# Storing a convolution's last rows through a 32x32 turn, and moving the first page turns and the opening loads

## The chip, the core and the metric

The kernel runs on one core of a Trainium2 chip. The metric is the device time of one execution in microseconds (us); the kernel before was timed three times. Its engines are TensorE (PE; its weight loads are listed as PEld), VectorE (DVE), ScalarE (ACT), GpSimd (POOL) and SyncE (SP), which issues every DMA of this kernel. They run side by side and order themselves by semaphores.

## The reference

One layer of a decoder step for two groups of requests that share weights: a prompt of 512 tokens and 8 sample requests of one token each, whose past of 4096 tokens lies in 32 pages of 128 rows. Cut to what the change touches:

```
h   = rms_norm(x, norm_mix_g)                 # 512 prompt rows and 8 sample rows, 1024 wide
qkv, gz, b, a, q_a, kv_a = split(h @ w_in)    # qkv: 1536 channels
conv = silu(sum(qkv_ext[:, i:i+t] * w[i] for i in range(4)))    # qkv_ext: 3 earlier rows, then qkv
p_conv = qkv_ext[:, 512:]                     # output: the last 3 rows of the prompt, 3 x 1536
s_conv = qkv_ext[:, 1:]                       # output: per sample 2 old rows and the new row of qkv
y_mla  = softmax(mask(q_nope k_nope^T + q_pe k_pe^T)) v         # prompt attention, 4 heads, causal
# samples: for each of 32 pages: c_blk (128 x 256), k_nope = rms_norm(c_blk @ w_kv_b keys), online softmax
x = x + concat(y_gdn, y_mla) @ w_mix_out;  x = x + mem_attend(...);  x = x + swiglu(...)
```

## The kernel before

The kernel is a chain of blocks; at the end of each, all engines (SP too) meet at a barrier. Two times `recycle()` follows: it clears the semaphores and has one more barrier. The blocks that matter here:

1. **Opening** (`norm_transpose("mix", ...)`, loads in `stage1_loads`). SP issues x tile 0, the whole constant table `con` (128 x 1392, 696 KB, the identity in its first 128 columns), the gain `g_mix` as a column of single elements, x tiles 1 to 3, the 8 sample rows, and the first projection weights. ACT squares and sums each tile (L294) and makes its 1/rms; DVE finishes that (L318 to L320), scales the tile (L323), PE turns it 128x128 by 128x128 (L339), DVE takes the turned tile times the gain (L312). DVE and PE wait at the block's start for the table and the gain together (`con_in`, 32).
2. **Projections** (L502 and the lines around it), bound by PE.
3. **Prompt attention** (`attention("mla", ..., beside=LateFeatures)`). 16 items (4 query tiles by 4 heads), key widths 128, 256, 384, 512, four items each. The loop over n runs to 18, each engine with an order of its own: PE scores item n (L1057, L1061), turns the probabilities of n-2 (L1069), makes the output of n-3 (L1079), and then does `products(n)`; ACT makes exp of n (L1094), then `first_tap(n)`, then copies the turned probabilities of n-2 (L1104); DVE makes the maximum (L1116 to L1120), scales n-1 (L1125, L1126), copies the output of n-3 (L1131), then `step(n)`. `products`, `first_tap` and `step` are the methods of `LateFeatures`: gates, norms and cumulative decays of the other mixer, written by hand into the gaps, each part at its own n. `loads` is the SP queue of the block: the block tables, the old rows of s_conv, three stores of p_conv and eight of the new row of s_conv (each 1536 single elements, because a channel lies on its own partition), then the first group of 4 pages (two DMAs each), eight small copies `qparts` inside SBUF, and the waits for the copies and the stores.
4. **Page loop** (from L1543): SP loads the other pages one by one; PE turns each page (L1602 to L1607) into two banks, ACT takes the high part (L1824), DVE the low part (L2118), PE multiplies by the keys' weights (L1641). The block opens with the turn of pages 0 and 1: `turn_pages(0, 0)`, `take_high`, `take`. The recurrent mixer's 8 chunks run in the same loop. A `recycle()` stands before and behind it.

The later blocks are not touched.

Of the kernel before, what the change touches and what calls it, by code (L numbers as in the profile page):

```python
# [24 lines left out]
P = 128  # L25
DM = 1024
KD = DM // P
T = 512
# [110 lines left out]
def build_in(nc, io, ctx):  # L139
# [133 lines left out]
    def norm_transpose(tag, xs, gain, dst, ready, extra_sync, high, low):  # L273
# [7 lines left out]
        with nc.Block() as block:  # L281
# [20 lines left out]
            def _(dve):  # L302
                st = Steps(dve, sem(f"nt_dve_{tag}"))
                if ready is not None:
                    dve.wait_ge(*ready)

                def evacuate(i):

                    rows = xs[i][1]
                    for half in range(2):  # L310
# [16 lines left out]
                low(dve, 0)  # L327

# [27 lines left out]
    eps_set = sem("eps_set")  # L356
    tail_w_in = sem("tail_weights_in")
# [8 lines left out]
    def stage1_loads(sp):  # L366
        for t in range(NT):
            sp.dma_start(xt[:, t, :], x_t[t, :, :]).then_inc(x_in[t], 16)
            if t == 0:
                sp.dma_start(con[:], io["constants"][:, 0:C_ALL]).then_inc(con_in, 16)  # L370
                sp.dma_start(g_mix, gain_col("norm_mix_g", KD), allow_slow_non_contiguous=True).then_inc(con_in, 16)
        sp.dma_start(xt[0:NB, NT, :], x_s).then_inc(x_in[NT], 16)
        sp.dma_start(at(A_TAILW, KD, TAIL), w_in[:, :, CONV + H * HD:CONV + H * HD + TAIL]).then_inc(tail_w_in, 16)
# [41 lines left out]
    norm_transpose("mix", tiles, g_mix, hT, (con_in, 32), stage1_loads, high_rows, split_rows)  # L415
# [611 lines left out]
    def attention(tag, qT_of, kT_of, v_of, keys_of, scale, dst_of, rope_of=None, causal=False, base=0, beside=None, table=exp_only, outs=(5, 6)):  # L1027
# [9 lines left out]
        with nc.Block() as block:  # L1037
# [48 lines left out]
            def _(act):  # L1086
                table(act)
                for n in range(n_items + 3):
# [7 lines left out]
                    if beside:  # L1096
                        beside.first_tap(act, n)
                    m = n - 2
                    if 0 <= m < n_items:
# [4 lines left out]
                        nc.scalar.activation(probT[:, m % 2, 0:nk], bank[3 + m % 2][:, 0:nk], ACT.Copy).then_inc(a_pte, 1)  # L1104

# [136 lines left out]
    parts_in = sem("rope_queries_in")  # L1242

    class LateFeatures:
        @staticmethod
        def loads(sp):
            sp.dma_start(at(9216, 2 * P), io["constants"][:, C_BTRI:C_TABLE]).then_inc(table_in, 16)
            sp.dma_start(io["s_conv"][0, :, 0:TAPS - 2, :], io["state_gdn_conv"][0, :, 1:TAPS - 1, :]).then_inc(f_out, 16)
            for w in range(TAPS - 1):
                sp.dma_start(io["p_conv"][0, 0, w, :].rearrange("(c p) -> p c", p=P), qkv[:, :, T + w],  # L1250
                             allow_slow_non_contiguous=True).then_inc(f_out, 16)
            for b in range(NB):
                sp.dma_start(io["s_conv"][0, b, TAPS - 2, :].rearrange("(c p) -> p c", p=P), qkvs[:, :, b],
                             allow_slow_non_contiguous=True).then_inc(f_out, 16)
# [31 lines left out]
        def products(pe, n):  # L1286
# [13 lines left out]
            if n == 3:  # L1300
                pe.wait_ge(k_mask, 1)
# [3 lines left out]
                nc.tensor.matmul(bank[7][:, 64:64 + 2 * N2], ones, gate4.rearrange("p a n -> p (a n)"), start=True, stop=True).then_inc(f_gp, 1)  # L1305
            if n in AT_PRODUCTS:
# [6 lines left out]
                nc.tensor.matmul(bank[7 - half][:], bone, gtri[:, 8 * half:8 * half + 8, :].rearrange("p a b -> p (a b)"), start=True, stop=True).then_inc(f_gp, 1)  # L1313
            c = n - AT_SUMS
# [14 lines left out]
        def first_tap(act, n):  # L1329
# [13 lines left out]
            if n == 2:  # L1343
                for k in range(2):
                    nc.scalar.activation(wvv[:, k, :].rearrange("p (h w) -> p h w", h=H), w3[:, k, :, HD:2 * HD], ACT.Copy)
            if n == 5:
# [35 lines left out]
        def step(dve, n, of):  # L1382
            st = late_chain[0]
            if n == 0:
# [4 lines left out]
                nc.vector.memset(gate4, 0.0)  # L1389
                for hh, rows in enumerate(HALVES):  # L1390
# [26 lines left out]
            if n == 3:  # L1417
# [1757 lines left out]
```

## Time and profile before

| | |
|---|---|
| three timed runs | 1519.68, 1521.22, 1525.09 us (median 1521.22) |
| the profiled execution | 1529.9 us, of which its span 1527.7 us, granted clock 0.971 |
| PE busy | 1447.1 us (95%) |
| DVE, ACT, POOL busy | 870.1, 604.3, 168.9 us |
| DMA packets under 512 B | 67469 of 208817 |

Start times are counted from the span's start. "Idle before" in brackets is the time that the engine stood still ahead of an instruction, with what released it. A busy PE is not a PE at its peak: at the lower clock level the same matmul is busy for longer.

### The profile page before, as it was taken

What the parts mean: (1) busy time and instruction counts of PE and PEld (TensorE: products, weight loads), DVE (VectorE), ACT (ScalarE), POOL (GpSimd) and SP (SyncE); (2) the same over time, 40 slices, a digit from 0 to 9 for tenths busy, and PEclk for the clock granted to TensorE, in tenths of its full rate; (3) what the DMA queues carried; (4) which work ended last, traced back from release to release, by engine and by line L of the source; (5) the groups of instructions that cost most, each with busy time, mean ns of one, the idle gap of its engine ahead of it and who ended that gap; (6) DMA issues with size and microseconds to landing.
All of it is one profiled execution on the core that took longest, in us unless ns stands there. A gap on an engine that the chain in (4) does not pass through costs nothing. (4 is left out here: it accounts for less than half of the span.)

```text
span 1527.7 us, 28949 instructions
## 1 busy us (share of the span) xinstructions
PE 1447.1 (95%) x10252; PEld 1213.5 (79%) x10252; DVE 870.1 (57%) x1747; ACT 604.3 (40%) x1524; POOL 168.9 (11%) x227
## 2 busy tenths in 40 slices
PE   5999989599999999999999989998879999999998
PEld 5899964487777777777777778775559999999998
DVE  6486866467575767676667645667763332234221
ACT  5145435245454545454545432324243432223211
POOL 0000001012121212121212103252000000000000
PEclk9999978899999999999999979999899999999999
DMA  7122299533231313232224120528043332331331
GB/s 251 27 73 58 58 7 1 54 96 100 78 93 50 91 54 87 59 82 62 80 65 130 56 94 25 170 78 301 3 112 83 107 86 82 103 90 57 96 103 47
DMA packets 208817, 127.92 MB, mean 84 GB/s; under 512 B 67469, under 2 KB 194310, under 8 KB 208686
## 3 DMA queue, kind: packets, MB, share of 16 engines
q1 hardware_dynamic: 208694, 126.40, 34.1%
q8 instruction: 63, 1.03, 0.3%
q14 instruction: 60, 0.49, 0.1%
HBM read 120.05 MB, written 6.37 MB: 83 GB/s over the span
## 5 line engine op out<-in xcount | busy, mean ns | idle before, releaser
L1641 PE MATMUL bank<-keys_high,turned 128*128 128x512 f32 x1024 | 357.7, 409 | 2.8 <-DVE turned L2118 2.4
L1641 PEld LDWEIGHTS bank<-keys_high,turned 128*128 128x128 f32 x1024 | 192.6, 188 | 56.6 <-DVE turned L2118 6.2
L1824 ACT ACTIVATE turned<-bank 128x256 fp32r<-128x256 f32 x256 | 98.2, 384 | 291.0 <-PE bank L1641 186.1
L1641 PE MATMUL bank<-keys_low,turned 128*128 128x512 f32 x512 | 201.7, 394 | 0.0
L2118 DVE TENSOR_TENSOR turned<-bank,turned 128x256 fp32r<-128x256 f32 x256 | 108.2, 423 | 153.6 <-ACT turned L1824 151.9
L2133 DVE TENSOR_REDUCE arena<-arena 128x4 f32<-128x512 f32 x256 | 172.6, 674 | 23.0 <-ACT arena L1832 1.7
L1831 ACT ACTIVATE arena<-bank 128x512 f32<-128x512 f32 x256 | 151.8, 593 | 2.2 <-PE bank L1641 2.2
L2906 PE MATMUL bank<-h_high,ffn_high 128*128 128x260 f32 x704 | 142.3, 283 | 3.0 <-DVE h_low L2982 3.0
L2906 PE MATMUL bank<-h_low,ffn_high 128*128 128x260 f32 x704 | 142.5, 284 | 0.0
L2906 PE MATMUL bank<-h_high,ffn_low 128*128 128x260 f32 x704 | 141.9, 283 | 0.0
L2906 PEld LDWEIGHTS bank<-h_high,ffn_high 128*128 128x128 f32 x704 | 109.1, 190 | 3.1 <-issue 3.1
L1641 PEld LDWEIGHTS bank<-keys_low,turned 128*128 128x128 f32 x512 | 96.6, 189 | 16.9
L2906 PEld LDWEIGHTS bank<-h_low,ffn_high 128*128 128x128 f32 x704 | 109.0, 190 | 0.0
L2906 PEld LDWEIGHTS bank<-h_high,ffn_low 128*128 128x128 f32 x704 | 108.7, 189 | 0.0
L2959 DVE TENSOR_TENSOR ffn_low<-arena,ffn_high 128x1024 fp32r<-128x1024 f32 x43 | 52.6, 1225 | 75.0 <-ACT ffn_high L2915 75.0
L2915 ACT ACTIVATE ffn_high<-arena 128x1024 fp32r<-128x1024 f32 x43 | 45.5, 1060 | 70.2 <-DMA arena<-in_ffn_w_gate 56.6
L3068 PE MATMUL bank<-act_low,down_high 128*128 128x260 f32 x352 | 70.9, 283 | 0.0
L2966 DVE TENSOR_TENSOR inner_rows<-bank,arena 128x260 f32 (+1 forms) x44 | 16.9, 423 | 90.5 <-ACT arena L2921 90.4
L3068 PEld LDWEIGHTS bank<-act_low,down_high 128*128 128x128 f32 x352 | 54.2, 188 | 0.0
L567 PE MATMUL bank<-h_high,ring_high 128*128 128x260 f32 x256 | 52.3, 286 | 0.6 <-DVE arena L817 0.6
L2921 ACT ACTIVATE arena<-bank 128x260 f32<-128x260 f32 x44 | 14.7, 385 | 96.4 <-PE bank L2906 96.4
L567 PE MATMUL bank<-h_high,ring_low 128*128 128x260 f32 x256 | 51.5, 282 | 0.0
(559 smaller groups left out, 2912.9 us busy)
## 6 DMA issues: line engine op xcount, KB each, us to landing
arena<-in_cache_mla_ckv SPq DMA_DIRECT2D x256, 128.0 KB, 2.1
arena<-in_ffn_w_gate SPq DMA_DIRECT2D x22, 512.0 KB, 3.9
arena<-in_ffn_w_up SPq DMA_DIRECT2D x22, 512.0 KB, 5.2
arena<-in_ffn_w_down SPq DMA_DIRECT2D x16, 704.0 KB, 4.8
arena<-in_w_in SPq DMA_DIRECT2D x16, 512.0 KB, 3.9
arena<-in_cache_mla_kpe SPq DMA_DIRECT2D x256, 32.0 KB, 1.8
arena<-in_x_prompt SPq DMA_DIRECT2D x8, 512.0 KB, 7.1
arena<-in_cache_mem_k SPq DMA_DIRECT2D x1, 4096.0 KB, 16.1
```

Source lines behind the costliest of these rows:

```text
L567: last = nc.tensor.matmul(bank[b + j][:, 0:HALF_T], part3(wp[s])[:, k, :], row_part(m, k, slice(j * HALF_T, (j + 1) * HALF_T)), start=(k = ...
L1641: last = nc.tensor.matmul(bank[2 + n % 2][:], t[:, (2 * part + k) * P:(2 * part + k + 1) * P], w[wpart][:, k, :], start=(m == 0), stop=(m ...
L1824: nc.scalar.activation(turned[n % 2][:, 0:KL], bank[n % 2][:, 0:KL], ACT.Copy).then_inc(p_h, 1)
L1831: nc.scalar.activation(square[n % 2], keys[:], ACT.Square)
L2118: nc.vector.tensor_tensor(t[:, KL:2 * KL], bank[n % 2][:, 0:KL], t[:, 0:KL].bitcast(F32), ALU.subtract).then_inc(p_e, 1)
L2133: nc.vector.tensor_reduce(ssq[r][:, n, :], square[n % 2].rearrange("p (h w) -> p h w", h=H), AX, ALU.add).then_inc(p_r, 1)
L2906: last = nc.tensor.matmul(bank[4 * c + 2 * u + j][:, 0:HALF_T], fw[wp][2 * c + u][:, k, :], hp[rp][:, k, j * HALF_T:(j + 1) * HALF_T], sta ...
L2915: nc.scalar.activation(fr_high[s][:], fring[s].rearrange("p k n -> p (k n)"), ACT.Copy).then_inc(f_wh, 1)
L2921: last = nc.scalar.activation(gsil[c][:, j * HALF_T:(j + 1) * HALF_T], bank[4 * c + j][:, 0:HALF_T], ACT.Silu)
L2959: nc.vector.tensor_tensor(fr_low[s][:], fring[s].rearrange("p k n -> p (k n)"), fr_high[s][:].bitcast(F32), ALU.subtract).then_inc(f_w, 1)
L2966: last = nc.vector.tensor_tensor(act_T[:, f, j * HALF_T:(j + 1) * HALF_T].rearrange("p a t -> p (a t)"), bank[4 * c + 2 + j][:, 0:HALF_T], ...
L3068: last = nc.tensor.matmul(bank[2 * c + j][:, 0:HALF_T], dw[wp][n][:, k, :], inner(rp, kk_, slice(j * HALF_T, (j + 1) * HALF_T)), start=(kk ...
```

## The change

Four things are changed. (1) In the opening the table is loaded in two parts, the identity behind x tile 0 and the rest behind the sample rows; the gain goes behind x tile 1. PE waits for the identity alone, DVE for the gain at its first take, and for the rest of the table at the block's end. (2) The last taps are no longer stored element by element: ACT copies them into `tap_cols` (n = 3), DVE turns them by 32x32 blocks into `tap_rows` (n = 9), and SP stores runs of 32 channels with eight DMAs, behind the page loads and the `qparts` copies and behind a wait for the turn. (3) ACT's `first_tap(n)` stands behind the copy of the turned probabilities; on PE the turn of `uw` moves from n = 2 to n = 3 behind the gate sums, and the key row from n = 4 to n = 5; DVE takes `urow` at n = 4 and not 3. (4) The turn of pages 0 and 1 is done at n = 17 of the attention, and the page loop opens with semaphore increments in its place.

```
@@ norm_transpose: DVE and PE
-                if ready is not None:
-                    dve.wait_ge(*ready)
...
+                    if i == 0:
+                        dve.wait_ge(mix_gain_in, 16)
                     for half in range(2):
                         dve.wait_ge(s_tr, 2 * i + half + 1)
...
                 low(dve, 0)
+                dve.wait_ge(con_rest_in, 16)
@@ stage1_loads
             sp.dma_start(xt[:, t, :], x_t[t, :, :]).then_inc(x_in[t], 16)
             if t == 0:
-                sp.dma_start(con[:], io["constants"][:, 0:C_ALL]).then_inc(con_in, 16)
-                sp.dma_start(g_mix, gain_col("norm_mix_g", KD), ...).then_inc(con_in, 16)
+                sp.dma_start(ident, io["constants"][:, C_ID:C_ID + P]).then_inc(con_in, 16)
+            if t == 1:
+                sp.dma_start(g_mix, gain_col("norm_mix_g", KD), ...).then_inc(mix_gain_in, 16)
         sp.dma_start(xt[0:NB, NT, :], x_s).then_inc(x_in[NT], 16)
+        sp.dma_start(con[:, P:C_ALL], io["constants"][:, P:C_ALL]).then_inc(con_rest_in, 16)
@@ attention, ACT
-                    if beside:
-                        beside.first_tap(act, n)
                     m = n - 2
                     if 0 <= m < n_items:
...
                         nc.scalar.activation(probT[...], bank[3 + m % 2][:, 0:nk], ACT.Copy).then_inc(a_pte, 1)
+                    if beside:
+                        beside.first_tap(act, n)
@@ LateFeatures.loads
-            for w in range(TAPS - 1):
-                sp.dma_start(io["p_conv"][0, 0, w, :].rearrange("(c p) -> p c", p=P), qkv[:, :, T + w], ...).then_inc(f_out, 16)
-            for b in range(NB):
-                sp.dma_start(io["s_conv"][0, b, TAPS - 2, :].rearrange("(c p) -> p c", p=P), qkvs[:, :, b], ...).then_inc(f_out, 16)
             load_pages(sp, 0, 0, GROUPS_C[:1])
             ... qparts copies ...
+            sp.wait_ge(taps_turned, 1)
+            for a in range(4):
+                rows = slice(32 * a, 32 * a + NCC)
+                sp.dma_start(io["p_conv"][0, 0, :, :].rearrange("w (c a j) -> a c w j", a=4, j=32)[a], tap_rows[rows, 0:TAPS - 1, :]).then_inc(f_out, 16)
+                sp.dma_start(io["s_conv"][0, :, TAPS - 2, :].rearrange("b (c a j) -> a c b j", a=4, j=32)[a], tap_rows[rows, TAPS - 1:TAPS - 1 + NB, :]).then_inc(f_out, 16)
             sp.wait_ge(parts_in, 16 * 2 * GROUP)
-            sp.wait_ge(f_out, 16 * (TAPS + NB))
+            sp.wait_ge(f_out, 16 * (1 + 2 * 4))
@@ LateFeatures.products, PE
-            if n == 2:
-                pe.wait_ge(h_u, 3)
-                nc.tensor.transpose(bank[7][0:NB * H, 0:HD], uw, ident).then_inc(h_turned, 1)
-            if n == 4:
+            if n == 5:
                 pe.wait_ge(k_mask, 1)
                 ... the key row, 4 matmuls ...
             if n == 3:
-                pe.wait_ge(k_mask, 1)
                 pe.wait_ge(f_g, 2)
                 ... the gate sums, 2 matmuls ...
+                pe.wait_ge(h_u, 3)
+                nc.tensor.transpose(bank[6][0:NB * H, 0:HD], uw, ident).then_inc(h_turned, 1)
+            if n == n_first:                       # n_first = 17
+                pe.wait_ge(c_in[0][0], 32 * GROUP)
+                for m in range(2):
+                    nc.tensor.transpose(bank[m][:, 0:P], cpage[0][:, m, 0:P], ident)
+                    nc.tensor.transpose(bank[m][:, P:2 * P], cpage[0][:, m, P:2 * P], ident).then_inc(first_turned, 1)
@@ LateFeatures.first_tap, ACT
+            if n == 3:
+                act.wait_ge(taps_blank, 1)
+                nc.scalar.activation(tap_cols[:, 0:TAPS - 1, 0:NCC]..., qkv[:, :, T:T + TAPS - 1], ACT.Copy)
+                nc.scalar.activation(tap_cols[:, TAPS - 1:TAPS - 1 + NB, 0:NCC]..., qkvs, ACT.Copy).then_inc(taps_staged, 1)
+            if n == n_first:
+                for m in range(2):
+                    act.wait_ge(first_turned, m + 1)
+                    nc.scalar.activation(turned[m][:, 0:KL], bank[m][:, 0:KL], ACT.Copy).then_inc(first_high, 1)
@@ LateFeatures.step, DVE
+                nc.vector.memset(tap_cols, 0.0).then_inc(taps_blank, 1)          # n == 0
-            if n == 3:
+            if n == 4:
                 dve.wait_ge(h_turned, 1)
                 ... copies of urow and pick4, k_mask ...
+            if n == 9:
+                dve.wait_ge(taps_staged, 1)
+                nc.vector.transpose(tap_rows (128 x 352), tap_cols).then_inc(taps_turned, 1)
+            if n == n_first:
+                for m in range(2):
+                    dve.wait_ge(first_high, m + 1)
+                    nc.vector.tensor_tensor(turned[m][:, KL:2 * KL], bank[m][:, 0:KL], turned[m][:, 0:KL].bitcast(F32), ALU.subtract)
@@ the page loop's opening: PE, ACT, DVE
-            pe.wait_ge(c_in[0][0], 32 * GROUP)
-            turn_pages(0, 0)
+            pe.sem_inc(p_t, 2)
-            take_high(0, 0)
-            take_high(1, 1)
+            act.sem_inc(p_h, 2)
+            dve.sem_inc(p_e, 2)
...
-            take(0, 0)
-            take(1, 1)
```

## Rows read from the trace of the kernel before

**Rows 1.** Waits of PE in the attention: line, releaser, us, times, longest

```profile
PE bank L1602 <- PEq L152: 12.6, 1, 12.6
PE bank L1294 <- DVE arena L1416: 3.8, 1, 3.8
PE bank L1079 <- ACT arena L1104: 3.7, 3, 2.2
```

**Rows 2.** SP's queue in order of time: start, us, instruction

```profile
205.14 2.27 SPq L1250 DMA_DIRECT2D out_p_conv<-arena  x3
207.46 56.72 SPq L1253 DMA_DIRECT2D out_s_conv<-arena  x8
...
277.38 8.70 SPq L1258 DMA_DIRECT2D keep<-keep  x8
```

**Rows 3.** SP's own waits from 200 to 300 us

```profile
SPq L1037 <- DMA keep<-keep: 1.8, 1, 1.8
```

**Rows 4.** Timeline, the attention's end and the page loop's start

```profile
277.52 0.18 DVE L1478 TENSOR_TENSOR keep<-arena,keep 128x32 f32<-128x32 f32 x1
...
289.78 0.48 DVE L2135 MEMSET arena<- 128x512 f32 x1 [12.07 <-PEq L152]
...
290.18 0.23 DVE L2136 TENSOR_REDUCE arena<-con 128x4 f32<-128x128 f32 x1
...
292.54 0.80 PE L1641 MATMUL bank<-keys_high,turned 128*128 128x512 f32 x1 [1.66 <-DVE turned L2118]
...
296.42 0.34 SPq L1157 DMA_DIRECT2D arena<-in_cache_mla_kpe  x1
...
296.53 0.43 DVE L2127 STREAM_TRANSPOSE arena<-arena 128x256 f32<-128x256 f32 x1
...
300.50 0.22 PEld L1602 LDWEIGHTS bank<-con,arena 128*128 128x128 f32 x1
```

**Rows 5.** Timeline, the block change behind the page loop

```profile
906.62 0.17 DVE L1974 COPY keep<-bank 128x8 f32<-128x8 f32 x1 [0.76 <-PE bank L1664]
...
909.78 0.55 PE L2356 MATMUL bank<-keep,con 128*128 128x32 f32 x2 [3.19 <-PEq L152]
```

**Rows 6.** Timeline, n = 2 and 3 of the attention

```profile
214.64 0.35 DVE L1439 COPY arena<-arena 64x16 f32<-64x16 f32 x2
...
216.75 0.61 PE L1304 MATMUL bank<-arena 128*128 128x16 f32 x2 [0.93 <-DVE arena L1420]
```

**Rows 7.** Timeline, n = 9 of the attention on ACT, and PE behind it

```profile
242.52 1.04 ACT L1361 ACTIVATE arena<-arena 128x1024 f32<-128x1024 f32 x1
...
246.02 0.36 ACT L1104 ACTIVATE arena<-bank 128x256 f32<-128x256 f32 x1
...
246.43 0.71 PE L1079 MATMUL bank<-arena 128*128 128x128 f32 x4 [2.20 <-ACT arena L1104]
```

**Rows 8.** Stretches: from:to, us, busy PE PEld DVE ACT POOL, PEclk, DMA, GB/s

```profile
203.00:232.00 29.00, 22.60 (x66) 14.00 (x66) 18.81 (x89) 9.31 (x33) 3.43 (x6) 0.56 1.51 9
248.00:254.00 6.00, 6.00 (x16) 3.33 (x15) 3.49 (x9) 2.69 (x7) 0.09 (x1) 0.50 0.54 2
...
292.50:297.50 5.00, 4.96 (x35) 3.94 (x36) 1.62 (x5) 0.94 (x3) 2.58 (x11) 0.71 0.34 97
```

**Rows 9.** Timeline of the opening

```profile
5.48 1.06 ACT L294 ACTIVATE arena<-arena 128x1024 f32<-128x1024 f32 x1 [2.21 <-DMA arena<-in_x_prompt]
5.63 0.41 SPq L373 DMA_DIRECT2D arena<-in_w_in  x1
...
8.47 0.15 DVE L318 TENSOR_SCALAR small<-small 128x1 f32<-128x1 f32 x1 [6.76 <-DMA gcol<-in_norm_mix_g]
...
10.22 1.06 ACT L294 ACTIVATE arena<-arena 128x1024 f32<-128x1024 f32 x1 [3.03 <-DMA arena<-in_x_prompt]
...
23.88 2.16 SPq L377 DMA_DIRECT2D arena<-in_w_in  x3
```

**Rows 10.** DMA issues of the first 30 us: count, KB, median us to landing

```profile
arena<-in_w_in SPq DMA_DIRECT2D x1, 2848.0 KB, 14.6
```

More of the change, by code:

```diff
@@ L356, in build_in @@
     eps_set = sem("eps_set")
+    mix_gain_in, con_rest_in = sem("mix_gain_in"), sem("constants_rest_in")
     tail_w_in = sem("tail_weights_in")
@@ L369, in stage1_loads @@
             if t == 0:
-                sp.dma_start(con[:], io["constants"][:, 0:C_ALL]).then_inc(con_in, 16)
-                sp.dma_start(g_mix, gain_col("norm_mix_g", KD), allow_slow_non_contiguous=True).then_inc(con_in, 16)
+                sp.dma_start(ident, io["constants"][:, C_ID:C_ID + P]).then_inc(con_in, 16)
+            if t == 1:
+                sp.dma_start(g_mix, gain_col("norm_mix_g", KD), allow_slow_non_contiguous=True).then_inc(mix_gain_in, 16)
         sp.dma_start(xt[0:NB, NT, :], x_s).then_inc(x_in[NT], 16)
+        sp.dma_start(con[:, P:C_ALL], io["constants"][:, P:C_ALL]).then_inc(con_rest_in, 16)
         sp.dma_start(at(A_TAILW, KD, TAIL), w_in[:, :, CONV + H * HD:CONV + H * HD + TAIL]).then_inc(tail_w_in, 16)
@@ L413, in split_rows @@
         last.then_inc(h_split, 1)
-    norm_transpose("mix", tiles, g_mix, hT, (con_in, 32), stage1_loads, high_rows, split_rows)
+    norm_transpose("mix", tiles, g_mix, hT, (con_in, 16), stage1_loads, high_rows, split_rows)
     qkv = at(A_QKV, NCC, TAPS - 1 + T)
@@ L1242, in build_in @@
     parts_in = sem("rope_queries_in")
+    taps_blank, taps_staged, taps_turned = sem("conv_taps_blank"), sem("conv_taps_staged"), sem("conv_taps_turned")
+    tap_cols, tap_rows = at(17824, TAPS - 1 + NB, 32), at(18176, TAPS - 1 + NB, 32)
+    first_turned, first_high = sem("first_pages_turned"), sem("first_pages_high")
+    n_first = NT * H + 1
     class LateFeatures:
@@ L1248, in loads @@
             sp.dma_start(io["s_conv"][0, :, 0:TAPS - 2, :], io["state_gdn_conv"][0, :, 1:TAPS - 1, :]).then_inc(f_out, 16)
-            for w in range(TAPS - 1):
-                sp.dma_start(io["p_conv"][0, 0, w, :].rearrange("(c p) -> p c", p=P), qkv[:, :, T + w],
-                             allow_slow_non_contiguous=True).then_inc(f_out, 16)
-            for b in range(NB):
-                sp.dma_start(io["s_conv"][0, b, TAPS - 2, :].rearrange("(c p) -> p c", p=P), qkvs[:, :, b],
-                             allow_slow_non_contiguous=True).then_inc(f_out, 16)
             load_pages(sp, 0, 0, GROUPS_C[:1])
@@ L1345, in first_tap @@
                     nc.scalar.activation(wvv[:, k, :].rearrange("p (h w) -> p h w", h=H), w3[:, k, :, HD:2 * HD], ACT.Copy)
+            if n == 3:
+                act.wait_ge(taps_blank, 1)
+                nc.scalar.activation(tap_cols[:, 0:TAPS - 1, 0:NCC].rearrange("p w c -> p c w"), qkv[:, :, T:T + TAPS - 1], ACT.Copy)
+                nc.scalar.activation(tap_cols[:, TAPS - 1:TAPS - 1 + NB, 0:NCC].rearrange("p b c -> p c b"), qkvs, ACT.Copy).then_inc(taps_staged, 1)
+            if n == n_first:
+                for m in range(2):
+                    act.wait_ge(first_turned, m + 1)
+                    nc.scalar.activation(turned[m][:, 0:KL], bank[m][:, 0:KL], ACT.Copy).then_inc(first_high, 1)
             if n == 5:
```

3 lines of the change are left out of this document (2 added, 1 removed).

## The prediction

> **What bounds the kernel now.** I read the page first. PE is busy for 95% of the span, but the strip by slices shows one slice in the middle where it is half idle. The waits of PE in that stretch name the reason: PE stands still for 12.6 us ahead of the first page turn, released by a block change and not by data [rows 1]. The timeline says who was late: the last computing instruction of the attention ends at 277.70 us and the page loop's first one starts at 289.78 [rows 4]. SP's queue fills that hole. From 205.14 SP issues the eleven element stores; the eight of s_conv alone keep it for 56.72 us, and only behind the page loads come the eight copies, until 286.08 [rows 2]; then SP waits 1.8 us more for the copies to land [rows 3]. So the attention's end is bound by SP's queue, the attention itself by the hand-written order of PE and ACT, and nearly all the rest by PE, so that time won in either passes on to the end: behind the page loop's start no SP arrival is on the chain.
>
> The sum is made against the profiled execution, 1529.9 us (span 1527.7, 2.2 around it). It lies 8.7 us above the median of the timed runs, 1521.22; I take the difference over unchanged to the median, with one exception in the rivals.
>
> **The opening.** DVE's first step waits for the gain, until 8.47, though ACT has had tile 0 since 5.48; ACT waits for x tile 1 until 10.22 [rows 9]. The second wait sets the pace: tile 0 is done well before. In the 4.74 us between the two tiles land 696 KB of table, 4 KB of gain in single elements and 512 KB of x. Afterwards 64 KB of identity and 512 KB of x are in that place. By bytes alone tile 1 comes 4.74 x 576/1212 = 2.25 us behind tile 0, at 7.7; if the gain's elements held the queue for about 1 us of it, 3.74 x 576/1212 = 1.78, at 7.3. So tile 1 is 2.5 to 2.9 us earlier, and behind it runs the same train of tiles. The gain now lies ahead of tile 2 and is needed only by DVE's first take, behind the scaling of tile 1; the rest of the table comes ahead of the projection weights and is waited for at the block's end only. Both are covered: the weights land at 5.63 + 14.6 = 20.2 us and the block ends at 23.88 [rows 9, 10]; the bytes in all are the same. With 2.7 less it ends at 21.2, still behind the weights, which are next in line at 1 us more (so at most 3.6 in all). The added DMA costs SP 0.41 us [rows 9] behind the x tiles. **-2.7**, bounds -1.5 (tile 2 held up by the gain) and -3.6.
> The Trainium skill ("DMA: Bandwidth & Descriptors", "Rules for kernel authors" and "Latency and other measured facts") says that small transfers should be joined, since under 64 KB one pays mostly overhead, about 2 us of fixed cost; that speaks against cutting the table in two. If it fell on tile 1 the term would be some -0.7 by that page (an estimate); the rows show two tiles and a table following one another in 4.74 us, so I don't charge it.
>
> **SP's queue in the attention.** Removed: eleven stores of 1536 single elements, 59 us of issue [rows 2]. The queue now has the tables, the old rows, the page loads (13.2 us today, from 264.18 to 277.38) and the eight copies (8.70), so it comes to the turn's wait by about 227 [rows 2]. The turn is DVE's work at n = 9, beside ACT's long exponentials at 242.52 [rows 7]. Nothing else is queued behind that wait. Then eight stores: 144 + 384 = 528 runs of 128 bytes in all instead of 16896 elements. Issue of one is bounded by the p_conv stores, 2.27/3 = 0.76 us for 1536 elements with the queue empty, and by the s_conv stores, 7.1 us with it full [rows 2]. At 56.72/12288 = 4.6 ns a piece, 528 pieces are 2.4 us, so the queue doesn't fill and 0.76 is the nearer: 243 + 6.1 + 1.8 for landing, as the copies' [rows 3], = 251, 26 us ahead of the compute's end at 277.70. SP is then no longer last. What is late next is DVE's last copy. What remains is the block change: 1.9 us from SP's end (286.08 + 1.8) to 289.78 [rows 2 to 4], and 2.99 from the last DVE instruction (906.79) to the next block's at the other such place [rows 5]. The hole was 12.08 us; I take 2.5 for what remains. **-9.6**, bounds -9.1 and -10.2.
>
> **The orders in the attention.** Three edits. ACT's copy ahead of first_tap: PE's output waits three times for that copy, 3.7 us, the longest 2.20 at n = 9 to 11, where ACT did exponentials from before 242.52 to 246.02 ahead of the copy [rows 1, 7]. That goes; the exponentials are then between the copy and the next exp, which comes a little later than now, but the turn that needs it is two items on. Behind the 2.20 us wait the clock fell: in 248 to 254 the granted level was 0.50, 1.2 GHz, with PE busy throughout [rows 8]. If the wait goes and the clock stays, up to 6.0 x 0.5 = 3.0 us come back; ACT has to catch up some 2.7 us there, so small waits will stay, and I take half, 1.5.
> The turn of uw: PE waits 3.8 us at n = 2 for DVE's reflection chain [rows 1]. Moved behind the gate sums, PE does item 3 in that time, but then it waits for the gates, DVE's copies at 214.99. The products of n = 3 start at 216.75 today, behind a further wait for DVE [rows 6]; afterwards 215.0 plus 0.5 for the turn: 1.3 us earlier, less than the wait since DVE is the chain there. Bounds 0 and 3.8. The key row, two matmuls a head moved to n = 5, shifts work and removes none; its reader on ACT stands ahead of an exp that waits for the same PE anyway: 0.
> Added: a memset of 352 columns at n = 0 (128x512: 0.48 [rows 4], so 0.33), two small ACT copies at n = 3 (some 0.5, under ACT's wait for the next maximum), the turn of 352 columns at n = 9 (0.43 for 256 [rows 4], so 0.6). If DVE's idle time didn't hide them they would cost 1.4; the memset stands ahead of the gates' chain and I leave 0.2 for it out of the 1.3. Sum: 3.7 + 1.5 + 1.1 = **-6.3**, bounds +1 and -9.
>
> **The first page turns.** In the page loop the first product stood behind the turn and waited 1.66 us for DVE; it started at 292.54. Now it waits for DVE's increments, behind the memset and the reduction that end at 290.41 [rows 4], some 0.5 us of increments: 291.0, **-1.5**. The clock there was 0.71 over 5 us [rows 8] and stays so with a shorter hole; if it stayed up, 1.5 us more. The pages of group 1 are the next thing late: issued by 296.76, first used at 300.50 [rows 4]; of the 3.7 us between, 2.2 are left. In the attention n = 17 gets four turns, two ACT copies and two DVE subtractions that run in turns. The nearest row is the wait that they cause today, 1.66 us [rows 4]; they stand on DVE ahead of its last two steps, and DVE waits for PE there in part, so **+1.0** (0 to 2).
>
> Sum: -2.7 - 9.6 - 6.3 - 1.5 + 1.0 = -19.1. The profiled execution becomes 1510.8; the median 1521.2 - 19.1 = **1502**.
>
> **Rivals.** *The orders don't pay.* ACT's lag comes back elsewhere and PE waits as long for exp as it did for the copy: 3.7 + 1.5 gone, DVE's chain unchanged. Then -2.7 - 9.6 - 0.5 = -12.8, 1508. For it: ACT has the same work in the same items. Against: PE's output, not the exp, was what ended its waits [rows 1].
> *The clock gives more.* PE stood at half level for most of 203 to 232 (0.56 granted [rows 8]) while waiting for DVE. If the attention's first part runs at full level from earlier, and 248 to 254 and the page loop's start keep it, 1.5 + 1.5 and some 4 of 22.60 busy us come back: -26, 1495. Against: the wait for the gates stays, and it is of the kind behind which the level fell.
> *The element stores cost less without the profiler.* If all 8.7 us between profile and median arise in SP's 59 us, the hole in a timed run is about 3 us: -10.4, 1511. No row speaks for it but the difference itself.
> *Slower: the runs of 128 bytes cost what the elements cost.* If each of the eight stores takes SP 7.1 us, as those of s_conv do [rows 2], SP ends at 243 + 57 + 2 = 302, 14 us behind today's 287.9, with 2.7 and 1.5 off before and behind: +10, 1531. It decides from (287.9 + 4 - 2 - 243)/8 = 5.9 us a store. Against: 0.76 us for three times the pieces, when the queue was empty.
> The Trainium skill ("DMA: Bandwidth & Descriptors", "Specifications") has a transfer below 512 bytes go by read and write again, and these runs are below; no run here shows its price, and the rival above is what it would come to at worst.
> *The change doesn't do what it says:* the turn comes so late in DVE's order that SP is last again by a little; -5 at most is then left of the -9.6, 1507, within the first rival's place.
>
> **How the numbers follow.** Forecast 0.58 (its own range 1497 to 1506), orders don't pay or SP a little late 0.19, clock gives more 0.11, profiler 0.07, slower 0.05 (of which a lower level through the whole attention, +9, is 0.01). Range 1494 to 1511: it holds all but the tails and the slow side. A measurement here tells 0.3%, 4.6 us, from no change: faster 0.94, same 0.02, slower 0.04.
>
> **What would show it.** SP's eight stores under 1 us each and its end well before DVE's last copy; the hole ahead of the page loop's first instruction 2 to 3 us; no wait of PE for L1104's copy and 1.00 granted where 248 to 254 was; the opening block's end near 21; the first key product within 1.3 us of the loop's first instruction. The prediction is wrong if SP still ends the attention, or if the attention's compute takes as long as before.

## The result and the profile after

The changed kernel takes 1510.06 us (median of 5 runs, 1509.27 to 1513.54), beside 1522.33 (5 runs, 1519.68 to 1527.56) for the kernel before: ratio 0.9917, interval 0.9896 to 0.9938. Run again beside two of its variants it took 1510.33 (12 runs) beside 1519.21 (24 runs): 0.9941, interval 0.9924 to 0.9959. So it is 9 to 12 us faster. The prediction said 19.1 us faster and 1502 us, with 1494 to 1511 as its range. One of the 12 runs of `before_no_stores` below took 3494.15 us and is left out of its ratio.

The profiled execution of the changed kernel took 1510.06 us (span 1507.8). Against the profiled execution of before (1529.9) that is 19.8 less, nearly the sum of the prediction. But the trace of before turned out to be of an unusually long execution: of the 88 timed runs of that kernel in this study one came as near to it as 1529.14, and its median was 1519 to 1522. Its code profiled once more (`before_again` below) took 1519.21. The readings below therefore use more than one trace of either kernel's code. The stages, in us, from the timelines and the spans (the attention starts at SP's first DMA of its block, its compute ends with DVE's last instruction, the page loop starts with DVE's memset; in brackets the time since the column before):

```
                   attention   compute ends    loop starts      first key product  loop ends          span
before             203.83      277.70 (73.87)  289.78 (12.08)   292.54 (2.76)      906.79 (614.25)    1527.7
before_again       205.14      274.84 (69.70)  276.82 (1.98)    279.57 (2.75)      895.79 (616.22)    1517.0
before_no_stores   204.04      275.26 (71.22)  276.92 (1.66)    279.67 (2.75)      896.30 (616.63)    1517.8
before_opening     202.54      273.73 (71.19)  275.38 (1.65)    278.13 (2.75)      895.09 (616.96)    1516.3
after              203.15      268.31 (65.16)  270.09 (1.78)    270.77 (0.68)      886.86 (616.09)    1507.8
after_again        202.71      267.84 (65.13)  269.61 (1.77)    270.30 (0.69)      888.05 (617.75)    1510.0
after_old_stores   203.49      269.35 (65.86)  273.46 (4.11)    274.14 (0.68)      890.66 (616.52)    1511.7
after_tap_first    202.83      272.74 (69.91)  274.50 (1.76)    275.19 (0.69)      889.89 (614.70)    1510.7
after_late_turn    202.28      272.17 (69.89)  274.20 (2.03)    276.60 (2.40)      891.60 (615.00)    1512.9
```

The page loop takes 614 to 618 us and what is behind it 620.8 to 622, in both kernels alike: that scatter, some 3 us, stands between any two traces.

SP's queue of the changed kernel, in order of time (answers to [rows 2]; start, us, instruction):

```profile
203.15 0.37 SPq L1256 DMA_DIRECT2D arena<-in_constants  x1
...
212.17 5.35 SPq L1261 DMA_DIRECT2D keep<-keep  x8
239.13 0.39 SPq L1265 DMA_DIRECT2D out_p_conv<-arena  x1
239.56 0.33 SPq L1266 DMA_DIRECT2D out_s_conv<-arena  x1
...
242.00 0.37 SPq L1266 DMA_DIRECT2D out_s_conv<-arena  x1
270.75 0.39 SPq L1160 DMA_DIRECT2D arena<-in_cache_mla_ckv  x1
```

Its waits up to 300 us, SP's first (answer to [rows 3]), then PE's and DVE's (answer to [rows 1]; what waits, releaser, us, times, longest):

```profile
SPq L1265 <- DVE arena L1443: 21.6, 1, 21.6
SPq L1268 <- DMA out_s_conv<-arena: 1.1, 1, 1.1
```

```profile
PE bank L1308 <- DVE arena L1466: 3.5, 1, 3.5
...
PE bank L1668 <- DVEq L2165: 3.3, 1, 3.3
...
DVE arena L2161 <- PEq L152: 1.8, 1, 1.8
...
PE bank L1334 <- ACT arena L1393: 1.2, 1, 1.2
...
PE bank L1298 <- DVE arena L1405: 1.0, 1, 1.0
```

SP stands 21.6 us at the turn, then issues eight stores in 3.2 us and is through by 243.5, 25 us ahead of the compute's end. PE no longer waits for L1106, the copy that was L1104. The wait of 3.8 us for the reflection chain has become one of 3.5 for the gates at n = 3. The timeline of the attention's end and the page loop's start (answers to [rows 4]):

```profile
268.13 0.18 DVE L1505 TENSOR_TENSOR keep<-arena,keep 128x32 f32<-128x32 f32 x1
270.09 0.48 DVE L2161 MEMSET arena<- 128x512 f32 x1 [1.77 <-PEq L152]
...
270.77 0.47 PE L1668 MATMUL bank<-keys_high,turned 128*128 128x512 f32 x1 [3.28 <-DVEq L2165]
```

Between the last instruction of the one block and the first of the next lie 1.77 us: with no queue behind, this is the bare change of blocks. The first product follows 0.68 us later; before it was 2.76.

The timelines of n = 3 and n = 9 (answers to [rows 6] and [rows 7]), and of the opening (answers to [rows 9]):

```profile
215.03 0.61 PE L1308 MATMUL bank<-arena 128*128 128x16 f32 x2 [3.46 <-DVE arena L1466]
...
238.53 0.37 ACT L1106 ACTIVATE arena<-bank 128x256 f32<-128x256 f32 x1
238.57 0.53 DVE L1443 STREAM_TRANSPOSE arena<-arena 128x352 f32<-128x352 f32 x1
...
239.00 1.04 ACT L1380 ACTIVATE arena<-arena 128x1024 f32<-128x1024 f32 x1
```

```profile
7.27 0.15 DVE L318 TENSOR_SCALAR small<-small 128x1 f32<-128x1 f32 x1 [5.56 <-ACT small L296]
...
8.41 1.06 ACT L294 ACTIVATE arena<-arena 128x1024 f32<-128x1024 f32 x1 [1.18 <-DMA arena<-in_x_prompt]
```

ACT's copy now stands ahead of the long exponentials. Tile 1 is read at 8.41 instead of 10.22. Stretches of the changed kernel follow (answers to [rows 8], same columns). PEclk is the granted clock; it is called the level below, and 1.00 stands for 2.4 GHz, 0.50 for 1.2 GHz:

```profile
203.00:232.00 29.00, 24.33 (x75) 15.28 (x76) 19.88 (x94) 10.34 (x38) 5.85 (x9) 0.59 0.16 33
248.00:254.00 6.00, 6.00 (x28) 3.18 (x27) 5.42 (x14) 4.42 (x10) 2.54 (x1) 1.00 0.01 3
```

### The profile page after: what moved, and what is told of

Same layout as the page of the kernel before. It is cut to its first block and busy times, and to the rows that moved or that the text cites. A ratio compares the mean times of both kernels' runs of the same rounds, so it can differ in the third digit from the quotient of the medians.

```text
span 1507.8 us, 28955 instructions
## 1 busy us (share of the span) xinstructions
PE 1442.4 (96%) x10252; PEld 1212.4 (80%) x10252; DVE 869.7 (58%) x1749; ACT 604.9 (40%) x1526; POOL 169.2 (11%) x227
```

## The experiments

Each was timed in turn with the kernel before on the same chip, so a ratio compares runs of one chip. The chip was 0 for `before_again`, `before_no_stores`, `after_old_stores` and `after_tap_first`, 9 for `before_opening`, `after_late_turn`, `after_fill_open` and `after_fill_attn`, and 4 for the last three; for the first pair none is on record. Traces of different groups are therefore traces of different chips.

**The kernel before, once more** (`before_again`: no edit). 

> The kernel before, unchanged, for a second trace and more times. The profiled execution of before was 1529.9 us, its timed runs 1519.7 to 1527.6 with a median of 1522.3. Theory S (the element stores of p_conv and s_conv take SP a length that differs between executions): the new trace's span differs from 1527.7 us, and the difference lies between the first s_conv store and the page loop's first instruction (82.3 us before), with everything ahead of it and behind it within 1 us of before. Rival E (the spread lies elsewhere): that stretch is 82.3 us again within 1 us, and the difference is in the page loop or behind it. Ratio to before 1.000 within 0.003.

It took 1519.3 us (12 runs) beside 1521.19 (34 runs): 0.9987, interval 0.9975 to 0.9999. Identical code differs by 0.13%, so differences of that size carry nothing here. SP's queue in its trace (against [rows 2]), and its waits of PE (against [rows 1]):

```profile
206.44 2.28 SPq L1250 DMA_DIRECT2D out_p_conv<-arena  x3
208.76 49.38 SPq L1253 DMA_DIRECT2D out_s_conv<-arena  x8
...
268.41 5.35 SPq L1258 DMA_DIRECT2D keep<-keep  x8
```

```profile
PE bank L1079 <- ACT arena L1104: 4.5, 4, 2.2
PE bank L1294 <- DVE arena L1416: 3.8, 1, 3.8
...
PE bank L1602 <- PEq L152: 2.5, 1, 2.5
```

The same eight stores took 49.38 us here instead of 56.72, the copies 5.35 instead of 8.70. SP was through at 273.76 plus 1.2 us for the landing, at about the same time as DVE (274.84): PE's wait of 12.6 us is one of 2.5. From the first s_conv store to the loop's start are 68.1 us instead of 82.3; 10.1 of the difference are the hole and 4.2 the compute. What lies ahead is 1.3 us later and what lies behind 2.3 us longer, more than the 1 us that was expected. Behind the same 2.2 us wait for L1104 the level of 248 to 254 was 1.00 in this execution, not 0.50:

```profile
248.00:254.00 6.00, 5.58 (x23) 2.81 (x24) 5.58 (x9) 3.83 (x8) 2.35 (x1) 1.00 0.80 0
```

**Before, without the element stores** (`before_no_stores`: the eleven DMAs and their counts go; the last taps of p_conv and s_conv are left out).

```
-            for w in range(TAPS - 1):
-                sp.dma_start(io["p_conv"][0, 0, w, :]..., qkv[:, :, T + w], ...).then_inc(f_out, 16)
-            for b in range(NB):
-                sp.dma_start(io["s_conv"][0, b, TAPS - 2, :]..., qkvs[:, :, b], ...).then_inc(f_out, 16)
```

> The kernel before without its eleven element stores (p_conv and the new row of s_conv are not written); nothing else is changed. In the trace SP is then at the barrier by about 230 us, the hole ahead of the page loop falls from 12.1 to 2 us, the attention's compute keeps its 74 us. Theory S: in timed runs, where the median is 7.6 us under the profiled execution, the hole is only some 4.5 us, so 2.5 us are won: 1520 us, and the times of the runs lie closer together (within 4 us) than those of before (8 us). Rival E: 10 us are won in timed runs too: 1512 us.

1518.85 us: 0.9985, interval 0.9974 to 0.9996, which is what `before_again` gave. Taken away altogether, the stores give back 0.5 us against `before_again` and 2.3 against before, not 9.6. In its trace SP has done all its work by 219.8, the hole is 1.66 us, and the compute is 71.22 us and not 74. The other runs lie 5.0 us apart, those of `before_again` 6.2: taking the stores away hardly narrowed them, so most of the scatter of timed runs is not shown to come from the stores. With the stores, the compute of before, some 70 to 71 us long, ends at about the time that SP does: 274.84 beside 275.0 in `before_again`, 273.73 beside 272.2 in `before_opening`.

**After, with the element stores at the head of SP's queue again** (`after_old_stores`: the turn is still made, but not stored).

```
+            for w in range(TAPS - 1):
+                sp.dma_start(io["p_conv"][0, 0, w, :]..., qkv[:, :, T + w], ...).then_inc(f_out, 16)
+            for b in range(NB):
+                sp.dma_start(io["s_conv"][0, b, TAPS - 2, :]..., qkvs[:, :, b], ...).then_inc(f_out, 16)
             load_pages(sp, 0, 0, GROUPS_C[:1])
...
-            sp.wait_ge(taps_turned, 1)
-            for a in range(4):
-                ... the two stores of tap_rows ...
```

> The changed kernel with the eleven element stores back at the head of the queue in place of the eight stores behind the turn; the turn itself is still made. If SP's queue sets the end of the attention, the shorter compute gains nothing: the attention's compute ends near 268 us, SP ends at 287 as before, and only the opening (0.7 us at the attention's start) and the first product's 2.1 us are left: before less 2.8, 1519.5 us. If the gain came from the orders and not from the stores: 1511 us, with the hole under 4 us.

1513.53 us (1507.41 to 1520.31): 0.9952, interval 0.9934 to 0.9971. SP's queue and PE's wait at the loop's start:

```profile
207.18 43.26 SPq L1262 DMA_DIRECT2D out_s_conv<-arena  x8
...
264.74 5.57 SPq L1267 DMA_DIRECT2D keep<-keep  x8
```

```profile
PE bank L1669 <- DVEq L2166: 5.9, 1, 5.9
```

With the compute at 65.86 us the stores are last again, though they took 43.26 us only: the hole is 4.11 us. SP ends at 270.3 and not at 287, so neither of the two times expected came out. By the trace the new stores are worth 2.3 us of hole (4.11 less 1.78) once the compute is shorter; the timed ratios (0.9952 beside 0.9917 and 0.9941) say 2 to 5 us, with intervals that overlap. Its runs lie 13 us apart, but so do, with 12, those of `after_tap_first`, which has the new stores: the spread tells nothing here.

**After, with first_tap ahead of the copy again** (`after_tap_first`).

```
+                    if beside:
+                        beside.first_tap(act, n)
                     m = n - 2
...
-                    if beside:
-                        beside.first_tap(act, n)
```

> The changed kernel with first_tap ahead of the copy of the turned probabilities on ACT, as before; all else as changed. Theory (the copy ended PE's waits and the clock fell behind the longest): PE waits again 2 to 4 us for that copy, the granted level is 0.50 for some 6 us behind n = 9, and the time is 4 to 6 us longer than the changed kernel, 1515 us. Rival (ACT's lag only moves): within 1 us of the changed kernel, 1510 us.

1513.79 us: 0.9962, interval 0.9946 to 0.9978, which overlaps the second interval of after. The compute is 69.91 us, 4.8 longer, and PE waits for the copy as in before:

```profile
PE bank L1083 <- ACT arena L1108: 6.3, 6, 2.2
```

Two variants below, `after_late_turn` and `after_fill_open`, have a compute as long as this with the order of after and a level that rises late. That is not what happened here: DVE's turn of n = 9 comes 35.6 us behind the attention's start, 35.4 in after, and from it to the compute's end are 34.3 us instead of 29.7. First after, then this kernel, then `after_late_turn`:

```profile
238.57 0.53 DVE L1443 STREAM_TRANSPOSE arena<-arena 128x352 f32<-128x352 f32 x1
```

```profile
238.41 0.54 DVE L1443 STREAM_TRANSPOSE arena<-arena 128x352 f32<-128x352 f32 x1
```

```profile
242.72 0.53 DVE L1443 STREAM_TRANSPOSE arena<-arena 128x352 f32<-128x352 f32 x1
```

The level stayed at 1.00 behind these waits (238 to 256, in three stretches of 6 us). The order is worth the waits that it removes, 4.6 us of them behind n = 9; no clock comes with it.

**Before, with the opening of after** (`before_opening`: the first block's loads and waits alone, part (1) of the change).

```
-                sp.dma_start(con[:], io["constants"][:, 0:C_ALL]).then_inc(con_in, 16)
-                sp.dma_start(g_mix, gain_col("norm_mix_g", KD), ...).then_inc(con_in, 16)
+                sp.dma_start(ident, io["constants"][:, C_ID:C_ID + P]).then_inc(con_in, 16)
... and the other lines of norm_transpose and stage1_loads in the diff above ...
```

> The kernel before with the changed opening alone (table in two parts, gain behind x tile 1, the two waits). The projections' first instruction comes at 22.1 us and not 23.8. Theory W (the projections start with PE at the lower clock level, and an earlier start meets a later rise of the level): of the 1.8 us only 0.5 to 1.3 are left at the attention's start, and the time falls by 1 us: 1520. Rival (it all reaches the end): the attention starts 1.8 us earlier than in the traces of before (203.8 to 205.1): 1519.4.

1517.78 us beside 1520.49: 0.9978, interval 0.9961 to 0.9995, which is 3.3 us, 0.8 to 5.9, beside the 0.13% between equal codes. Its projections start at 22.24, 1.7 us sooner than in before (23.90), and its attention at 202.54, 1.8 us ahead of the mean of the three traces with the old opening. That is the rival's place and not theory W's; but those three traces lie 1.3 us apart, and the time doesn't tell the two from each other.

**After, with the first pages turned in the loop again** (`after_late_turn`).

```
-    n_first = NT * H + 1
+    n_first = -1
-            pe.sem_inc(p_t, 2)
+            pe.wait_ge(c_in[0][0], 32 * GROUP)
+            turn_pages(0, 0)
-            act.sem_inc(p_h, 2)
+            take_high(0, 0)
+            take_high(1, 1)
-            dve.sem_inc(p_e, 2)
...
+            take(0, 0)
+            take(1, 1)
```

> The changed kernel with pages 0 and 1 turned in the page loop as before, none at n = 17. Theory: the loop's first key product comes 2.75 us behind the loop's first instruction and not 0.7, and the attention's compute ends 0.5 to 1 us earlier: 1 to 1.5 us slower than the changed kernel, 1510. Rival (what stands behind the first products, the page loads or the mixer's first chunk, is late anyway): the loop's end moves by under 0.5 us, 1509.

1513.76 us: 0.9949, interval 0.993 to 0.9967: 3.4 to 3.7 us over after by the medians, 1 to 5 by the ratios, with intervals that overlap. The first key product comes 2.40 us behind the loop's start instead of 0.68. The whole of its attention can't be compared with after's: the level was at 0.50 up to 230 us and 0.68 from 230 to 240, where after has 1.00,

```profile
230.00:240.00 10.00, 10.00 (x28) 4.96 (x26) 4.71 (x16) 2.94 (x10) 4.54 (x4) 0.68 0.00 0
```

and the compute is 69.89 us with the same work on PE less four turns. But the loss lies wholly ahead of n = 9: DVE's turn comes at 242.72, 40.4 us behind the attention's start, 5.0 later than in after. From there to the compute's end both run at 1.00, and the 29.45 us here are 0.29 less than after's 29.74. So the turns of pages 0 and 1 cost the attention 0.3 us, not 1.0.

**Idle products on PE.** In `after_fill_open` eight products of the identity run ahead of the projections, so that PE is busy before them; in `after_fill_attn` twelve run in the attention's step 3, in PE's 3.5 us standstill; `after_fill_both` has these twelve and five more in step 0; `after_sums_n4` has no idle product but moves the gate sums, for which PE stands still, from step 3 to step 4.

```
             if n == 0:
+                for _ in range(5):             # after_fill_both
+                    nc.tensor.matmul(bank[7][:, 2 * P:3 * P], ident, ident, start=True, stop=True)
                 pe.wait_ge(h_u, 1)
...
-            if n == 3:
+            if n == 4:                         # after_sums_n4
             if n == 3:
+                for _ in range(12):            # after_fill_attn, after_fill_both
+                    nc.tensor.matmul(bank[7][:, 2 * P:3 * P], ident, ident, start=True, stop=True)
                 pe.wait_ge(f_g, 2)
...
+            for _ in range(8):                 # after_fill_open, the projections
+                nc.tensor.matmul(bank[7][:, 0:P], ident, ident, start=True, stop=True)
             pe.wait_ge(h_split, 1)
```

> The changed kernel with eight more matmuls of the identity on PE at the start of the projections, where PE stands still for 3.7 us; their result is not used. Theory W: the clock level rises up to 2 us earlier in the projections (matmuls of 128x392 at 0.34 and not 0.53 us), the attention starts 0.7 to 1 us earlier. Rival: the level rises at the same place in the work, nothing is won, or the added matmuls delay the first products by up to 0.3 us.

1510.57 us (8 runs): 0.9943, interval 0.9922 to 0.9963. The first projection comes at 25.44 instead of 23.96, later by the products themselves, but its products are short at once, and the 28th starts at 30.16 us instead of 31.16. That 1.0 us is gone by the attention's start (203.31): the level of 160 to 180, 1.00 in after, was

```profile
160.00:180.00 20.00, 18.04 (x137) 17.41 (x137) 16.87 (x26) 9.97 (x19) 0.00 (x0) 0.91 0.26 75
```

Its profiled execution took 1516.22 us, with an attention of 70.22.

> The changed kernel with twelve more matmuls of the identity on PE at n = 3 of the attention, where PE stands still for 3.5 us for the gates at the lower clock level; their result is not used. Theory: the standing still keeps the level low (0.50 granted until about 225 us); with the filling the level rises some us earlier, and since PE is the chain of n = 4 to 6, the attention's compute falls from 65.2 us by 2 to 5. Rival (DVE and ACT are the chain there): the level rises earlier and the compute is 65 us as it was, or the filling delays the gates by up to 1 us.

1508.42 us (6 runs): 0.9926, interval 0.9902 to 0.9949. The stretches behind the filled standstill, first of after, then of this kernel (columns as in [rows 8]):

```profile
215.00:220.00 5.00, 4.97 (x15) 3.02 (x15) 4.28 (x18) 1.61 (x8) 0.00 (x0) 0.50 0.15 6
220.00:225.00 5.00, 5.00 (x15) 3.38 (x16) 3.05 (x16) 2.01 (x8) 0.00 (x0) 0.50 0.02 3
```

```profile
215.00:220.00 5.00, 4.48 (x27) 3.05 (x26) 4.64 (x21) 1.60 (x8) 0.00 (x0) 0.99 0.21 8
220.00:225.00 5.00, 4.96 (x17) 2.72 (x16) 3.07 (x16) 2.04 (x8) 0.00 (x0) 0.69 0.00 0
```

The level rises at about 215 us instead of 228 (after's is 0.71 in 225 to 230), is at 0.50 once more from 222 to 225, and the compute is 62.27 us, 2.9 shorter. The time is 2 us below after's, with intervals that overlap.

The changed kernel once more (`after_again`, no edit). 

> The changed kernel once more, for a second trace and times beside those of the next two kernels. If the 65.2 us of its attention's compute in the first trace are the rule, the trace shows 65 to 66 us again, its level rises some 25 us into the block, and the median comes out at 1510 us. If the attention has two lengths for the same program (69.9 and 70.2 us were seen in two variants with the same order), the trace may show about 70 us, with the level at 0.50 until some 34 us into the block and a time of 1514 to 1516 us; the timed runs then lie in two groups some 4 to 5 us apart.

That is the second pair of times at the head of the section on the result; the compute was 65.13 us, as in after.

> The changed kernel with the twelve idle products in the attention's step 3 of the last call, and five more in step 0, ahead of TensorE's wait for the lengths of the reflection vectors (1.0 us in that trace). Theory 1: any standstill of TensorE in the block's first ten microseconds puts off the level's rise; with this one filled the level is at 1.00 before 215 us into the span, the compute of the attention falls below 62.3 us, and the time comes out 1 to 2 us under 1508.4. Rival: only the 3.5 us standstill of step 3 counted; the five products cost their own 5 x 0.23 = 1.2 us less the 1.0 us of the wait that they fill, the level rises at 215 us as before, and the time stays within 1 us of 1508.4.

1510.1 us (9 runs): 0.9938, interval 0.9918 to 0.9959. Step 0 filled brings nothing more. PE stands 1.0 us at L1073 between 218 and 221, and then:

```profile
215.00:218.00 3.00, 2.93 (x21) 2.11 (x19) 2.68 (x14) 0.87 (x5) 0.00 (x0) 1.00 0.18 8
...
221.00:224.00 3.00, 2.98 (x11) 2.53 (x12) 2.64 (x14) 1.01 (x6) 0.00 (x0) 0.51 0.00 0
224.00:227.00 3.00, 3.00 (x5) 1.32 (x6) 0.25 (x2) 0.97 (x2) 0.00 (x0) 0.50 0.00 0
```

The level falls behind that wait, and the compute is 66.60 us, longer than after's. That the wait made it fall is not shown: four traces have a wait of 2.2 us at n = 9 to 11 without a fall.

> The changed kernel with TensorE's gate sums and the turn of uw moved from step 3 to step 4 of the attention, so that the 3.5 us wait for VectorE's gates is met one step later, behind further scores. Theory 1: the wait was a matter of order; behind step 4's scores 1 us or less of it is left, TensorE works through, the level rises at about 215 us as with the idle products, and the time is 1507 to 1509 us. Rival: VectorE is the engine that is late there (2.7 of each 3 us busy from 209 to 218 us); TensorE then stands as long at the normalised scores of steps 3 and 4 that queue behind the gates on VectorE, the level rises no sooner than at 228 us, and the time is 1510 us or up to 1514 us, since ScalarE's and VectorE's work on the sums comes a step later.

1510.39 us (10 runs): 0.9939, interval 0.992 to 0.9958, with a compute of 66.52 us. PE's wait moved:

```profile
PE bank L1073 <- DVE arena L1130: 2.9, 2, 2.7
```

The rival held: the level is at 0.50 until about 232 us. DVE is the engine that is late at n = 3; whichever product PE puts first, it waits for DVE 2.7 us a little later. None of the four is shown to beat the changed kernel: all intervals take in 0.9941.

## Why the prediction was right in direction and range, and 8 us off in its point

**SP's queue, -9.6: the step that failed, by its size.** The mechanism is as told: the stores take 0.33 to 0.39 us each, below the 0.76 that the sum took as the nearer bound, SP is done at 243.5, and the hole is the bare change of blocks, 1.8 us, where 2.5 was taken. But the hole that goes was 12.08 us in one trace and 1.98 in the next of the same code. The prediction took the 8.7 us between the profiled execution and the timed median "over unchanged", which put the whole hole into the median. `before_again` lies 10.7 us below the profiled before, and its hole is 10.1 us shorter; the other differences, -4.2 in the compute, +1.3 at the attention's start and +2.3 behind, come to almost nothing together. Against typical runs of before the term is -0.2 by the traces and -0.5 to -2.3 by `before_no_stores`. The rival "the element stores cost less without the profiler", 1511 at a chance of 0.07, had the size right; its reason is not borne out, since the short holes of `before_again` and `before_opening` are profiled too. The same eight stores took 43.26, 47.49, 49.38 and 56.72 us in four profiled executions, so the profiler alone does not make the difference. The first and the third are of one chip; whether the 56.72 belongs to its execution or to its chip, no run shows. From the first trace alone the question could have been put: its largest single stall, 12.6 us, was of the order of the 8.7 us by which it lay above the timed runs. The result lies outside the forecast's own 1497 to 1506; that the range of 1494 to 1511 holds it is owed to the rivals at 1508 and 1511, the second of them with the wrong reason.

**The orders in the attention, -6.3, and the turns' +1.0 there: right in sum, and in part by luck.** The compute went from 69.70, 71.22 and 71.19 us (the three other traces with before's orders) to 65.16 and 65.13: -5.6, against -5.3 forecast. It is nearly all the copy: undoing ACT's order alone brings 4.8 us of compute back, and PE's waits for it were 4.5 us in `before_again`, where the forecast had 3.7. The 1.5 us of clock were not there: the fall of 248 to 254 [rows 8] belongs to the profiled execution, and four traces with a 2.2 us wait in that place show none. The turns cost 0.3 us in the attention and not 1.0. So a copy worth 1.1 us more and turns that cost 0.7 less made up for a clock term that didn't come. The turn of uw, 1.3 less 0.2 for the memset, is of the right size as far as it can be read: the gate sums' products started 12.92 us behind the attention's start (216.75 less 203.83) and now start 11.88 behind it, but in the other three traces with the old order they start at 13.6 to 14.6, and in `after_again` at 12.4. "Orders don't pay", whose -12.8 leaves out the 1.1 of the turn of uw as well, is refuted.

**The opening, -2.7: half by the traces.** Tile 1 is 1.81 us sooner, not 2.5 to 2.9, and the projections start 1.8 sooner (22.09 against 23.90). The Trainium skill's rule that small transfers are mostly overhead ("DMA: Bandwidth & Descriptors", "Rules for kernel authors"), which the prediction set beside its sum and didn't charge, would have made it some -0.7 by the prediction's estimate from the page. The measured 1.81 lies between that and its -2.7. At the attention's start the lead is 1.4 us (204.3 on the mean of three traces, 202.9 of two), beside a scatter of 1.3 among equal kernels, and alone the opening was timed at 3.3 us, 0.8 to 5.9, which doesn't rule 2.7 out. One loss on the way can be read off PE's first products. In before they run 3.4 us before they become short, in after, 1.8 us sooner begun, 6.1. The lines show the first, the last fully long, the first short and the 28th product, of before and then of after (start, us, instruction):

```profile
25.78 0.67 PE L530 MATMUL bank<-tail_high,h_high 128*128 128x392 f32 x1 [3.69 <-DVE tail_low L807]
...
28.68 0.47 PE L530 MATMUL bank<-tail_high,h_high 128*128 128x320 f32 x1
...
29.21 0.31 PE L530 MATMUL bank<-tail_low,h_high 128*128 128x320 f32 x1
...
31.85 0.31 PE L530 MATMUL bank<-tail_high,h_high 128*128 128x320 f32 x1
```

```profile
23.96 0.67 PE L534 MATMUL bank<-tail_high,h_high 128*128 128x392 f32 x1 [3.69 <-DVE tail_low L811]
...
29.44 0.53 PE L534 MATMUL bank<-tail_high,h_high 128*128 128x392 f32 x1
...
30.01 0.34 PE L534 MATMUL bank<-tail_low,h_high 128*128 128x392 f32 x1
...
31.16 0.31 PE L534 MATMUL bank<-tail_high,h_high 128*128 128x320 f32 x1
```

At the 28th product 0.7 us of the lead of 1.8 is left (31.85 less 31.16): 1.1 us is lost, about what `after_fill_open` had won back there. In the second traces, `before_again` and `after_again`, 0.9 of 1.6 us is left.

**The first page turns, -1.5: -2.1.** The first key product follows 0.68 us behind the loop's start, 2.76 before; the wait for DVE's increments is what the sum said, and it is over 0.5 us sooner than the 291.0 less 289.78 that the sum took. Of the 2.1, `after_late_turn` brings 1.7 back. The group 1 pages were not late.

**The sum for typical runs:** -1.4 - 5.6 - 0.2 - 2.1 = -9.3, beside 9 to 12 timed. (The terms are the opening, the compute with the turns in it, the hole and the first product.) The slower rival (stores of 128-byte runs at 7.1 us each) missed by a factor of 18. "The clock gives more" did not come true either: the wait for the gates stayed, 3.5 us, and with it the half level to about 228 us. On runs of 128 bytes the Trainium skill ("DMA: Bandwidth & Descriptors", "Specifications") has transfers below 512 bytes go by read and write again. Whatever that costs, the last of the eight has landed 1.1 us behind its issue.

## What to carry to other kernels

When the profiled execution lies well above the timed median, look first whether its largest stall has the size of the difference. A stall made of thousands of small DMA pieces is a candidate: here its length went from 43 to 57 us between traces, so it should be priced by a second trace or by the shortest plausible length. Two things that end together hide each other: without the stores but with the long compute 0.5 to 2.3 us were won, and with the short compute the old stores made a hole that was 2.3 us longer in the trace. When two variants differ in length, set them side by side from a common instruction in the middle: the turn of n = 9 told apart the loss from an order and the loss from a late clock, which the totals (69.91 and 69.89 us) did not. Idle products that filled one standstill of TensorE shortened one trace by 2.9 us and, with a second standstill filled as well, another not at all; no gain in time is shown.

## What the runs showed of the hardware that was not expected

- Eight stores of 1536 single elements each took SP 56.72, 49.38, 47.49 and 43.26 us in four executions; the eight stores in runs of 128 bytes that carry these elements and p_conv's took 0.33 to 0.39 us each.
- The same order of instructions (up to step 17) had attentions of two lengths: 65.2 us, with the level at 1.00 from about 228 us, and 69.9 or 70.2 us (`after_late_turn`, `after_fill_open`), with it at 0.50 up to 230 us and 0.68 or 0.63 from there to 240. The whole difference lies ahead of the turn of n = 9: 35.4 us from the attention's start in the one case, 40.4 and 40.5 in the other, and 29.7 behind it in both (29.45 without the four page turns). What decides between them was not found; the six runs of `after_fill_open` at 1509 to 1511 us and the two at 1516 have the distance that these two lengths would give.
- The granted level and the products' length disagree at the projections' start: 24 to 30 us is at 1.00 in after, while its 128x392 products take 0.53 us; in `after_again` the same products stand beside 0.50. The product's length is the surer reading there.
